# Second layer on eight cores: attention output and feed-forward products as three rounded products each, weights split in halves of a slab

## Chip, cores and metric

The kernel runs on the 8 cores of one Trainium2 chip, one launch, every core the same program on its own 128 of 1024 tokens. The time is the device time in microseconds of the slowest core; lower is better.

## What is computed

Two layers on an input of 1024 tokens by 1024 channels. The first layer (a state-space scan beside a gated delta rule, then a feed-forward part) is not touched. The second, in float32, is

```python
mix = windowed_attention(x, w_qkv, sink, w_o)      # 16 query heads, 4 key heads, window of 128 to each side
x = layer_norm(DEEPNORM_ALPHA * x + mix, g, b)
h = jnp.square(jax.nn.relu(x @ mlp_w1))            # 1024 -> 4096
x = layer_norm(DEEPNORM_ALPHA * x + h @ mlp_w2, g, b)   # 4096 -> 1024
```

## The kernel before

The program is a row of phases; `phase_layer1` is the last and starts when every engine of the core has finished the first layer. A core does its own 128 tokens there, so each weight is used for 128 rows only and all of them (w_k, w_v, w_q, w_o, w1, w2) pass through the core once.

**Loads.** The weights come as slabs of 128 x 4096 floats (2 MB) in the order of `layer1_jobs()`: the second half of k and v (the first half, `w_k`, was loaded by the phase before), two of q, two of o, then w1 and w2 of the feed-forward part by turns, w1 one part ahead (eight parts of 512 hidden channels, one slab of each per part). SyncE issues them into `RW = 6` places of `l_w` (L2398), and from the seventh on each waits until TensorE has used the slab six before it.

**Attention.** TensorE makes k, v and q (L2430, L2436, L2445), then for four groups of heads scores (L2457), transposes of the exponentials (L2468) and the product with v (L2478). VectorE does the softmax's sums and maxima of group g + 1 (L2635 to L2643) while ScalarE does exponentials (L2563) and copies of transposes (L2574). It is one chain of short steps that hands over between three engines.

**Output product and feed-forward part.** TensorE transposes the rows (L2493), ScalarE copies them to `ao_t` (L2582), and the product with w_o is float32 (L2500): 16 matmuls of 128 x 512, each of which stands as two instructions in the trace. After the first normalization (L1851 to L1883) eight transposes (L2506) and one copy (L2588) make `x2_t`. A part of the feed-forward stage is then: 8 float32 matmuls with w1 (L2526), in their middle the four transposes of the part before (L2515); ScalarE's relu (L2594), VectorE's square (L2672), ScalarE's copy of the transposes (L2600); and 8 matmuls with w2 (L2537), which adds up all parts in two banks. The order on every engine is the order of the code.

**The first layer's form.** Its products are already made another way: ScalarE copies a slab of 128 x 2048 to a rounded type (`wh`, float32r, L2164), GpSimd (there) or VectorE (in the input phase, L591) takes the difference to `wl` (L2025), and `product()` (L109 to L111) makes three matmuls of rounded operands, high by high, high by low and low by high, into one sum.

Of the kernel before, what the change touches and what calls it, by code (L numbers as in the profile page):

```python
# [18 lines left out]
F32 = mybir.dt.float32  # L19
# [2288 lines left out]

def phase_layer1(nc, A, mem, out):
# [9 lines left out]
    RW = 6  # L2319
    jobs = layer1_jobs()  # L2320
    with ExitStack() as ctx:
        ph = Phase(nc, ctx, "l1")
        sb, sem = ph.sb, ph.sem
        w = sb("w", [P, RW, L1_SIZE])
        kt, qt = sb("kt", [P, 2, WIN]), sb("qt", [P, HEADS // 2, P])
        vt = sb("vt", [P, NW, GW])
        near, away, far = sb("near", [P, WIN]), sb("away", [P, WIN]), sb("far", [P, WIN])
        shift = sb("shift", [P, 2])
        slope, sink = sb("slope", [P, HEADS]), sb("sink", [P, HEADS])
        prob = sb("prob", [P, 2, REP, WIN])  # L2330
        pt = sb("pt", [P, NW, REP * P])
        top, ntop, lift, esink, den, rec = (sb(n, [P, KV, REP]) for n in ("top", "ntop", "lift", "esink", "den", "rec"))
        ao, ao_t = sb("ao", [P, D]), sb("ao_t", [P, KT, P])
# [4 lines left out]
        x2_t = sb("x2_t", [P, KT, P])  # L2338

        pos, h = (mem["w_k"][:, n * D:(n + 1) * D].rearrange("p (f c) -> p f c", f=2) for n in range(2))  # L2340
        h_t = ao[:, :].rearrange("p (f k c) -> p f k c", f=2, k=HALF // P)
# [3 lines left out]

        s_w = [sem(f"w{n}") for n in range(RW)]
        s_used = sem("used")
        s_sink = sem("sink")
# [27 lines left out]
        def wait_used(eng, n):  # L2376

            kind, s = jobs[n]
            if kind in ("kv", "q"):
                eng.wait_ge(s_proj, 2 + NW if kind == "kv" else 2 + NW + s + 1)  # L2380
            elif kind == "w1":
                eng.wait_ge(s_m1, s + 1)
            else:
                eng.wait_ge(s_used, sum(k in ("o", "w2") for k, _ in jobs[:n + 1]))
# [4 lines left out]
        with nc.Block() as block:  # L2389
            @block.sync  # L2390
            def _(sp):
                def load(n):
                    kind, s = jobs[n]
                    if n >= RW:
                        wait_used(sp, n - RW)
                    src = {"kv": "w_kv", "q": "w_q", "o": "w_o", "w1": "w1_1", "w2": "w2_1"}[kind]
                    cols = slice(L1_SIZE // 2 if kind == "kv" else 0, L1_SIZE)
                    sp.dma_start(w[:, n % RW, cols], A[src][s][:, cols]).then_inc(s_w[n % RW], 16)  # L2398
                load(0)
                load(1)  # L2400
                sp.dma_start(sink[:, :], A["attn_sink"].partition_broadcast(P)).then_inc(s_sink, 16)
                for n in range(2, RW):
                    load(n)
                for b, a in zip(par, ("ln_mix_g1", "ln_mix_b1", "ln_ffn_g1", "ln_ffn_b1")):
                    sp.dma_start(b[:, :], A[a].partition_broadcast(P)).then_inc(s_par, 16)
                for n in range(RW, len(jobs)):
                    load(n)
# [5 lines left out]
            def _(pool):  # L2413
# [4 lines left out]
                for k in range(HEADS):  # L2418
                    pool.memset(slope[:, k:k + 1], 2.0 ** (-8.0 * (k + 1) / HEADS)).then_inc(s_rel, 1)

            @block.tensor
            def _(pe):
                def slab(n):
                    pe.wait_ge(s_w[n % RW], 16 * (n // RW + 1))
                    return w[:, n % RW, :]


# [5 lines left out]
                kv = slab(0)  # L2433
                for t in range(NW):
                    for k in range(KT):
                        last = pe.matmul(ps[:, 2 + t, 0:GW], xt1[:, k, t * P:(t + 1) * P],  # L2436
                                         kv[:, (KT + k) * GW:(KT + k + 1) * GW], start=k == 0, stop=k == KT - 1)
                    last.then_inc(s_proj, 1)

                def queries(s):  # L2440

                    q = slab(1 + s)
                    for j in range(4):
                        for k in range(KT):
                            last = pe.matmul(ps[:, 5 + s, j * P:(j + 1) * P], q[:, k * HALF + j * P:k * HALF + (j + 1) * P],  # L2445
# [43 lines left out]
                for half in range(2):  # L2489
# [4 lines left out]
                    last.then_inc(s_aturn, 1)  # L2494
                for s in range(2):
                    o = slab(3 + s)
                    pe.wait_ge(s_at, s + 1)
                    for k in range(4):
                        for half in range(2):
                            last = pe.matmul(ps[:, half, :], ao_t[:, 4 * s + k, :],  # L2500
                                             o[:, k * D + half * HALF:k * D + (half + 1) * HALF],
                                             start=s == 0 and k == 0, stop=s == 1 and k == 3)
                    last.then_inc(s_used, 1)
# [302 lines left out]
```

## Time and profile before

| | us |
|---|---|
| median of 3 runs (lowest, highest) | 1621.4 (1618.28, 1622.99) |
| the profiled execution | 1623.82 |
| its span on the slowest core (core 1) | 1621.9 |
| spans of the eight cores | 1600.7 to 1621.9 |
| TensorE busy on core 1 | 1382.7 (85%) |
| VectorE / ScalarE / GpSimd busy | 718.9 / 612.9 / 408.5 |
| second layer on core 1 | from 1389.4 to the end |

The page's share of busy time is an average over stages. The part to read is the last 232 us: the chain that ended last lies on TensorE for nearly all of it, and the other three engines and, towards the end, the transfers are idle there for most of the time. In the timelines and chains the first column is the start in us from the span's start, the second the length. An "x16" of TensorE's float32 matmuls counts instructions, two to a matmul.

### The profile page before, as it was taken

The page shows a single profiled execution, that of the slowest core. Times are in us where ns is not written, and L with a number is a line of the kernel's source. Part 1 is how long each engine was busy: PE and PEld are TensorE (multiplying, and loading weights), DVE is VectorE, ACT ScalarE, POOL GpSimd, SP SyncE. Part 2 cuts the span into 40 slices and gives each one's busy share as a digit, 9 for nine tenths or more (in the row PEclk, how much of TensorE's full clock was granted, in tenths as well). Part 3 has the DMA queues.
Part 4 walks back from the last instruction along what each step waited for, and adds up shares of the span by engine and source line. Part 5 has one row for each costly group of instructions (what it writes and reads, how often), then busy time and mean ns, then how long its engine had stood idle before and what let it go on. Part 6 is the DMA issues. An engine that isn't in the chain of part 4 may idle for free. (4 is left out here: it accounts for less than half of the span.)

```text
span 1621.9 us, 19968 instructions; the slowest of 8 cores (1600.7 to 1621.9 us)
## 1 busy us (share of the span) xinstructions
PE 1382.7 (85%) x7674; PEld 1181.5 (73%) x7674; DVE 718.9 (44%) x1535; ACT 612.9 (38%) x1237; POOL 408.5 (25%) x366
## 2 busy tenths in 40 slices
PE   6999988999998587437889986769999998887997
PEld 6999988989998255326778875658898897663443
DVE  3855656555564488453764643242222124241001
ACT  4544345544454245534633424232333332141100
POOL 0000000000000362188652005653555553100000
PEclk9999999777899789557978977989999999897999
DMA  7223434333132600661131125333333340683770
GB/s 230 89 88 88 127 110 128 92 107 114 63 101 69 218 1 1 190 213 48 34 101 57 38 90 196 108 139 107 128 130 130 109 151 1 230 263 104 259 259 13
DMA packets 89469, 191.48 MB, mean 118 GB/s; under 512 B 5016, under 2 KB 67608, under 8 KB 78240
## 3 DMA queue, kind: packets, MB, share of 16 engines
q1 hardware_dynamic: 55456, 166.49, 31.8%
q10 hardware_dynamic: 33920, 23.73, 4.4%
q8 instruction: 61, 1.00, 0.3%
q14 instruction: 32, 0.26, 0.1%
HBM read 164.34 MB, written 25.87 MB: 117 GB/s over the span
## 5 line engine op out<-in xcount | busy, mean ns | idle before, releaser
L645 DVE SCALAR_TENSOR_TENSOR in_cacc<-in_cbuf,in_cw,in_cacc 128x128 f32<-128x128 f32 (+1 forms) x664 | 218.3, 406 | 126.0 <-ACT in_cacc L495 124.0
L109 PE MATMUL ps<-in_xh,in_wh 128*128 128x388 f32 (+3 forms) x752 | 252.6, 338 | 15.9 <-DVE in_wl L583 13.4
L110 PE MATMUL ps<-in_xl,in_wh 128*128 128x388 f32 (+3 forms) x752 | 249.0, 333 | 0.0
L111 PE MATMUL ps<-in_xh,in_wl 128*128 128x388 f32 (+3 forms) x752 | 248.7, 333 | 0.0
L2025 POOL TENSOR_TENSOR l_wl<-l_raw,l_wh 128x2048 fp32r<-128x2048 f32 x40 | 184.8, 4622 | 154.8 <-ACT l_wh L2164 154.8
L109 PEld LDWEIGHTS ps<-in_xh,in_wh 128*128 128x128 f32 (+2 forms) x752 | 148.5, 198 | 16.9 <-DVE in_wl L583 13.4
L110 PEld LDWEIGHTS ps<-in_xl,in_wh 128*128 128x128 f32 (+2 forms) x752 | 148.7, 198 | 0.4
L111 PEld LDWEIGHTS ps<-in_xh,in_wl 128*128 128x128 f32 (+2 forms) x752 | 148.1, 197 | 0.3
L787 POOL MEMSET sd_eps<- 128x1 f32 x1 | 0.1, 98 | 527.4 <-POOLq L293 527.4
L2270 DVE TENSOR_TENSOR xown<-xown_t 128x384 f32<-128x384 f32 x32 | 46.6, 1455 | 194.6 <-ACT xown_t L2194 194.5
L2164 ACT ACTIVATE l_wh<-l_raw 128x2048 fp32r<-128x2048 f32 x40 | 76.4, 1909 | 103.7 <-PE ps L111 96.5
L591 DVE TENSOR_TENSOR in_wl<-in_raw,in_wh 128x2048 fp32r<-128x2048 f32 (+1 forms) x26 | 59.3, 2281 | 73.0 <-ACT in_wh L444 73.0
L109 PE MATMUL ps<-l_mh,l_wh 128*128 128x384 f32 x256 | 86.4, 338 | 2.5 <-DVE l_ml L2258 2.5
L444 ACT ACTIVATE in_wh<-in_raw 128x2048 fp32r<-128x2048 f32 (+1 forms) x26 | 49.5, 1905 | 101.1 <-PE ps L111 100.1
L110 PE MATMUL ps<-l_ml,l_wh 128*128 128x384 f32 x256 | 86.4, 337 | 0.0
L111 PE MATMUL ps<-l_mh,l_wl 128*128 128x384 f32 x256 | 86.3, 337 | 0.0
L1362 PE MATMUL ps<-gd_kqt 128*128 128x128 f32 (+1 forms) x128 | 38.3, 469 | 55.8 <-DMA gd_kqt<-kt 32.6
L1341 POOL TENSOR_TENSOR xt<-gd_low,gd_inv 128x31 f32<-128x31 f32 (+15 forms) x124 | 61.4, 495 | 68.1 <-DVE gd_low L1683 58.3
L109 PE MATMUL ps<-l_wh,l_hh 128*128 128x512 f32 x192 | 76.0, 396 | 0.9 <-DVE l_hl L2263 0.9
L1362 PEld LDWEIGHTS ps<-gd_kqt 128*128 128x128 f32 x128 | 30.0, 294 | 63.0 <-DVE gd_qk L1654 21.1
L110 PE MATMUL ps<-l_wl,l_hh 128*128 128x512 f32 x192 | 75.9, 396 | 0.0
L111 PE MATMUL ps<-l_wh,l_hl 128*128 128x512 f32 x192 | 75.9, 396 | 0.0
(348 smaller groups left out, 2841.0 us busy)
## 6 DMA issues: line engine op xcount, KB each, us to landing
l_raw<-arg_w SPq DMA_DIRECT2D x32, 1024.0 KB, 4.9
l_w<-arg_w SPq DMA_DIRECT2D x16, 2048.0 KB, 10.2
in_raw<-arg_w_in SPq DMA_DIRECT2D x25, 1024.0 KB, 6.8
scr<-in_tok ACTq DMA_DIRECT2D x26, 512.0 KB, 3.4
l_raw<-arg_w_out SPq DMA_DIRECT2D x8, 1024.0 KB, 7.2
gd_ed<-fall SPq DMA_DIRECT2D x8, 704.0 KB, 7.3
gd_kqt<-kt SPq DMA_DIRECT2D x16, 320.0 KB, 5.6
kt<-in_sil ACTq DMA_DIRECT2D x8, 512.0 KB, 5.7
```

The costliest lines, as they stand in the source:

```text
L109: pe.matmul(out, wh, xh, start=first, stop=False)
L110: pe.matmul(out, wh, xl, start=False, stop=False)
L111: return pe.matmul(out, wl, xh, start=False, stop=last)
L444: act.activation(wh[:, u, 0:n], raw[:, u, 0:n], ACT.Copy).then_inc(s_wh, 1)
L591: dve.tensor_tensor(wl[:, u, 0:n], raw[:, u, 0:n], wh[:, u, 0:n].bitcast(F32), ALU.subtract).then_inc(s_wl, 1)
L645: ins = dve.scalar_tensor_tensor(out=out, in0=src, scalar=weight(v, j), in1=out, op0=ALU.mult, op1=ALU.add)
L787: pool.memset(eps[:, :], EPS).then_inc(s_eps, 1)
L1341: pool.tensor_tensor(part, low[:, q, k, rows].unsqueeze(2).broadcast_to([P, n, w]), inv[:, q, k:k + 1, 0:w].broadcast_to([P, n, w]), ALU.m ...
L1362: last = pe.matmul(ps[:, gram_bank(h, m), at:at + n * P], kqt[:, r, i, :], kqt[:, r, i:i + n, :].rearrange("p a i -> p (a i)"), start=True ...
L2025: pool.tensor_tensor(wl[:, n % SPLITS], raw[:, n % RAW], wh[:, n % SPLITS].bitcast(F32), ALU.subtract).then_inc(s_wl, 1)
L2164: act.activation(wh[:, n % SPLITS], raw[:, n % RAW], ACT.Copy).then_inc(s_wh, 1)
L2270: dve.tensor_tensor(sqr[:, f, :], pos[:, f, :], pos[:, f, :], ALU.mult).then_inc(s_sqr, 1)
```

## The change

Only `phase_layer1` changes, with a helper that lists halves of slabs.

- Loads are of half a slab, 128 x 2048 (1 MB), into seven places: six of `l_w` and, as seventh, the buffer `w_k`, which is free after the k product. A place of k, v or q is free after the product; one of the other weights as soon as its low part is made.
- Each half of w_o, w1 and w2 (36 in all, numbered j) is split: ScalarE copies it to `wh[j % 4]`, then the low part `wl[j % 4]` is made by GpSimd for j = 0 to 3 (the four halves of w_o, during attention) and by VectorE for all others. A place of the four is written again once TensorE has used the half four before.
- The transposed rows are split as well: ScalarE copies the high part from PSUM (`aoh`, `x2h`, `hh`), VectorE subtracts it for the low part (`aol`, `x2l`, `hl`).
- Each float32 matmul of w_o, w1 and w2 becomes the three of `product()`. k, v, q and the attention stay as they are.
- The square moves from VectorE to ScalarE (relu, then square). A square root on ScalarE ahead of the normalization loads its table there. The x2 transposes are handed on in two halves.

```diff
-    RW = 6
+    PIECE = L1_SIZE // 2
+    RAW, SPLITS = 7, 4
+    BY_POOL = tuple(range(4))
...
+        def rest(eng, j, done):
+            m = WHOLE + j
+            eng.wait_ge(s_wh, j + 1)
+            eng.tensor_tensor(wl[:, j % SPLITS], slot(m), wh[:, j % SPLITS].bitcast(F32), ALU.subtract).then_inc(done, 1)
...
             @block.sync
+                    if m == RAW - 1:
+                        sp.wait_ge(s_proj, 2)
+                    elif m >= RAW:
+                        wait_free(sp, m - RAW)
...
             @block.gpsimd
+                for j in BY_POOL:
+                    rest(pool, j, s_wl_pool)
...
             @block.tensor
+                def rows_times(kind, s, bank, hi, lo, first, last):
+                    for half in range(2):
+                        m = pieces.index((kind, s, half))
+                        wait_split(pe, m)
+                        high, low = wh[:, (m - WHOLE) % SPLITS], wl[:, (m - WHOLE) % SPLITS]
+                        for k in range(2):
+                            for n in range(2):
+                                c = slice(k * D + n * HALF, k * D + (n + 1) * HALF)
+                                ins = product(pe, ps[:, bank + n, :], hi[:, 2 * half + k, :], lo[:, 2 * half + k, :], high[:, c], low[:, c],
+                                              first and half == 0 and k == 0, last and half == 1 and k == 1)
+                        ins.then_inc(s_used, 1)
...
             @block.scalar
+                def split(j):
...
+                    wait_raw(act, m)
+                    if j >= SPLITS:
+                        wait_used(act, m - SPLITS)
+                    act.activation(wh[:, j % SPLITS], slot(m), ACT.Copy).then_inc(s_wh, 1)
                 exponentials(0)
                 for g in range(KV):
                     turned_out(g)
                     if g + 1 < KV:
                         exponentials(g + 1)
+                    split(g)
...
+                act.activation(ln1.dev[:, 0:1], eps[:, 0:1], ACT.Sqrt).then_inc(s_root, 1)
+                for j in range(4, 8):
+                    split(j)
...
                 for s in range(L1_PARTS):
+                    relu(s)
+                    if s >= 1:
+                        split(4 * s + 7)
+                    split(4 * s + 8)
+                    split(4 * s + 9)
                     act.wait_ge(s_hturn, s + 1)
...
+                    act.activation(hh[:, s % 2], ps[:, 6 + s % 2, :].rearrange("p (k c) -> p k c", c=P), ACT.Copy
                                    ).then_inc(s_ht, 1)
-                    if s + 1 < L1_PARTS:
-                        relu(s + 1)
+                    split(4 * s + 10)
...
             @block.vector
+                low_rows(0)
+                low_rows(1)
+                rest(dve, 4, s_wl_dve)
+                rest(dve, 5, s_wl_dve)
...
+                low_x(0)
+                low_x(1)
+                rest(dve, 6, s_wl_dve)
+                rest(dve, 7, s_wl_dve)
                 for s in range(L1_PARTS):
+                    if s >= 1:
+                        rest(dve, 4 * s + 7, s_wl_dve)
+                    if s < L1_PARTS - 1:
+                        rest(dve, 4 * s + 8, s_wl_dve)
+                    low_hidden(s)
+                    if s < L1_PARTS - 1:
+                        rest(dve, 4 * s + 9, s_wl_dve)
+                    if s < L1_PARTS - 1:
+                        rest(dve, 4 * s + 10, s_wl_dve)
```

Two places show what now stands between what. On ScalarE, groups 1 and 2 of the attention (L2574 before and L2626 now copy transposes, L2563 and L2615 are the exponentials); before:

```order
L2574 ACTIVATE l_pt<-ps 128x512 x3
L2563 ACTIVATE l_prob,l_den<-l_prob,l_ntop 128x384 x4
L2566 ACTIVATE l_esink<-l_lift 128x4
L2574 ACTIVATE l_pt<-ps 128x512 x3
L2563 ACTIVATE l_prob,l_den<-l_prob,l_ntop 128x384 x4
L2566 ACTIVATE l_esink<-l_lift 128x4
L2574 ACTIVATE l_pt<-ps 128x512 x3
```

and now, with L2635 the copy of a half slab:

```order
L2626 ACTIVATE l_pt<-ps 128x512 x3
L2615 ACTIVATE l_prob,l_den<-l_prob,l_ntop 128x384 x4
L2618 ACTIVATE l_esink<-l_lift 128x4
L2635 ACTIVATE l_wh<-l_w 128x2048
L2626 ACTIVATE l_pt<-ps 128x512 x3
L2615 ACTIVATE l_prob,l_den<-l_prob,l_ntop 128x384 x4
L2618 ACTIVATE l_esink<-l_lift 128x4
L2635 ACTIVATE l_wh<-w_k 128x2048
L2626 ACTIVATE l_pt<-ps 128x512 x3
```

A copy of 128 x 2048 now stands between the exponentials of one group and the transposes' copies of the same group. On VectorE, the feed-forward stage before is eight squares (L2672) between the two normalizations:

```order
L1879 TENSOR_TENSOR mix<-mix 128x1024
L1883 TENSOR_TENSOR mix<-mix 128x1024
L2672 TENSOR_TENSOR w_k<-w_k 128x512 x8
L1851 SCALAR_TENSOR_TENSOR mix<-mix,ps 128x1024
L1857 BN_STATS l_ln_stats<-mix 128x6 x2
```

and now its first parts are (L2429 is a low part of weights, L2745 that of x2, L2750 that of the hidden rows):

```order
L1883 TENSOR_TENSOR mix<-mix 128x1024
L2745 TENSOR_TENSOR l_x2l<-ps,l_x2h 128x512 x2
L2429 TENSOR_TENSOR l_wl<-l_w,l_wh 128x2048 x2
L2429 TENSOR_TENSOR l_wl<-w_k,l_wh 128x2048
L2750 TENSOR_TENSOR l_aol<-ps,l_aoh 128x512
L2429 TENSOR_TENSOR l_wl<-l_w,l_wh 128x2048 x4
L2750 TENSOR_TENSOR l_aol<-ps,l_aoh 128x512
L2429 TENSOR_TENSOR l_wl<-l_w,l_wh 128x2048 x2
```

Four subtractions of 128 x 2048 now stand between two low parts of hidden rows, where the squares stood alone.

## Rows read from the trace of the kernel before

**Rows 1.** The chain that ended last, core 1, its last 232 us

```profile
1389.47 12.23 PE ps L2430 x32
...
1466.47 14.68 PE ps L2500 x32
...
1481.17 1.23 DVE mix L1851
...
1484.03 1.28 ACT L1863
...
1489.93 1.98 PE ps L2506 x8
...
1493.01 13.36 PE ps L2526 x24
...
1510.24 6.87 PE ps L2537 x16
...
1520.54 0.44 PE ps L2515 x4
...
1524.41 6.87 PE ps L2537 x16
...
1602.62 0.61 ACT l_ao L2600
...
1610.44 1.23 DVE mix L1851
```

**Rows 2.** Timeline of TensorE, first layer: first of 36 rounded 128 x 512, and the next after them

```profile
1252.52 0.39 PE L109 MATMUL ps<-l_wh,l_hh 128*128 128x512 f32 x1
...
1260.92 0.33 PE L109 MATMUL ps<-l_mh,l_wh 128*128 128x384 f32 x1
```

**Rows 3.** Groups by line and shape (busy us, mean ns | idle before): weight splits elsewhere

```profile
L2164 ACT ACTIVATE l_wh<-l_raw 128x2048 fp32r<-128x2048 f32 x29 | 55.4, 1909 | 71.0 <-PE ps L111 71.0
...
L591 DVE TENSOR_TENSOR in_wl<-in_raw,in_wh 128x2048 fp32r<-128x2048 f32 x25 | 57.3, 2291 | 72.7 <-ACT in_wh L444 72.7
```

**Rows 4.** Windows on core 1 (stretch, length, busy by engine, granted clock, DMA share, GB/s)

```profile
1130.00:1360.00 230.00, 230.00 (x1155) 207.38 (x1154) 54.72 (x57) 75.36 (x82) 123.64 (x27) 1.00 0.34 120
1395.00:1425.00 30.00, 29.31 (x162) 23.79 (x160) 2.13 (x4) 2.73 (x6) 0.00 (x0) 1.00 1.01 344
1505.00:1575.00 70.00, 70.00 (x180) 31.97 (x179) 3.46 (x5) 5.97 (x10) 0.00 (x0) 1.00 0.85 297
```

**Rows 5.** Timeline of ScalarE and VectorE in the attention (idle time before, in brackets)

```profile
1443.55 1.08 ACT L2574 ACTIVATE l_pt<-ps 128x512 f32<-128x512 f32 x2 [2.90 <-PE ps L2468]
...
1451.84 1.09 ACT L2574 ACTIVATE l_pt<-ps 128x512 f32<-128x512 f32 x2 [1.86 <-PE ps L2468]
...
1459.37 0.60 ACT L2574 ACTIVATE l_pt<-ps 128x512 f32<-128x512 f32 x1 [1.11 <-PE ps L2468]
...
1455.26 0.16 DVE L2640 TENSOR_TENSOR l_top<-l_top,l_sink 128x4 f32<-128x4 f32 x1
```

**Rows 6.** Timeline of GpSimd and VectorE in the first layer, the same 5 us

```profile
1071.79 4.60 POOL L2025 TENSOR_TENSOR l_wl<-l_raw,l_wh 128x2048 fp32r<-128x2048 f32 x1 [3.57 <-ACT l_wh L2164]
...
1072.56 1.22 DVE L1851 SCALAR_TENSOR_TENSOR mix<-mix,ps 128x1024 f32<-128x1024 f32 x1 [26.01 <-PE ps L111]
...
1075.91 0.50 DVE L1869 SCALAR_TENSOR_TENSOR l_ln_off<-l_ln_mv,l_ln_rstd 128x1 f32<-128x1 f32 x1
```

**Rows 7.** Window on core 7, the start of its second layer

```profile
1395.00:1425.00 30.00, 26.63 (x179) 21.32 (x177) 10.42 (x22) 9.85 (x25) 0.00 (x0) 1.00 1.01 291
```

**Rows 8.** The chain that ended last on core 0, two pieces

```profile
1382.01 12.10 PE ps L2430 x32
...
1464.86 15.03 PE ps L2500 x32
```

**Rows 9.** Windows in the input phase, core 1

```profile
380.00:440.00 60.00, 60.00 (x363) 59.94 (x362) 27.13 (x75) 20.30 (x52) 0.00 (x0) 0.81 0.25 80
```

**Rows 10.** The same window on core 2

```profile
380.00:440.00 60.00, 60.00 (x419) 59.95 (x418) 38.49 (x100) 32.18 (x67) 0.00 (x0) 1.00 0.25 81
```

More of the change, by code:

```diff
@@ L2494, in _ @@
                     last.then_inc(s_aturn, 1)
-                for s in range(2):
[L2496 to L2503, printed above, removed]
+                def rows_times(kind, s, bank, hi, lo, first, last):
+                    for half in range(2):
+                        m = pieces.index((kind, s, half))
[7 more added lines that the diff above has]
+                        ins.then_inc(s_used, 1)
+                for s in range(2):
+                    pe.wait_ge(s_al, s + 1)
+                    rows_times("o", s, 0, aoh[:, 4 * s:4 * s + 4, :], aol[:, 4 * s:4 * s + 4, :], s == 0, s == 1)
                 pe.wait_ge(ln1.s_done, 1)
@@ L2516, in turn_hidden, with hidden @@
                     last.then_inc(s_hturn, 1)
[L2518 to L2520 removed]
+                def hidden(s):
                     if s >= 2:
                         pe.wait_ge(s_pos, s - 1)
[L2523 to L2528 removed]
@@ L2530, in second @@
-                def second(n, s):
-                    w2 = slab(n)
+                    for half in range(2):
+                        m = pieces.index(("w1", s, half))
+                        wait_split(pe, m)
+                        high, low = wh[:, (m - WHOLE) % SPLITS], wl[:, (m - WHOLE) % SPLITS]
+                        for k in range(4):
+                            if s == 0 and k == 0:
+                                pe.wait_ge(s_xl, half + 1)
+                            if half == 0 and k == 2 and s >= 1:
+                                turn_hidden(s - 1)
+                            c = slice(k * HALF, (k + 1) * HALF)
+                            last = product(pe, ps[:, 4 + s % 2, :], x2h[:, 4 * half + k, :], x2l[:, 4 * half + k, :], high[:, c], low[:, c],
+                                           half == 0 and k == 0, half == 1 and k == 3)
+                        last.then_inc((s_w1, s_m1)[half], 1)
@@ L2532, in second @@
+                def second(s):
                     if s == L1_PARTS - 1:
                         turn_hidden(s)
-                    pe.wait_ge(s_ht, s + 1)
-                    for k in range(4):
-                        for half in range(2):
-                            last = pe.matmul(ps[:, 2 + half, :], h_t[:, s % 2, k, :],
-                                             w2[:, k * D + half * HALF:k * D + (half + 1) * HALF],
-                                             start=s == 0 and k == 0, stop=s == L1_PARTS - 1 and k == 3)
```

154 lines of the change are left out of this document (94 added, 60 removed).

## The prediction

> **What bounds the kernel now.** I read the profile's page first: TensorE is busy 85% of the span, but that mean covers stages of different kinds. Then the chain that ended last. Its last stretch [rows 1] is what the change touches: the output product from 1466.47 to 1481.17, the first normalization and transposes to 1493.01, and the feed-forward stage to 1610.44, which is 117.4 us of TensorE without a gap. One part of that stage takes 14.17 us (from the product with w2 at 1510.24 to the next at 1524.41), and 13.73 of it is float32 matmuls: 16 instructions take 6.87 us, so one matmul of 128 x 512, two instructions, costs 0.859 us. The first 24 instructions took 13.36 us instead of 10.30, so 3.06 us is start-up after the pause. Next I read the windows [rows 4]: in the stage the granted clock is 1.00 (2.4 GHz), VectorE and ScalarE are busy for 5% and 9% of 70 us, and the transfers run at 297 GB/s with a busy share of 0.85. So TensorE is the limit there, and the transfers are next.
>
> **TensorE's new products.** The same form runs in the first layer [rows 2]: 36 rounded matmuls of 128 x 512 in 8.40 us, 0.2333 us each, at a granted clock of 1.00 [rows 4]. Three cost 0.700 us against 0.859. A part becomes 48 x 0.2333 + 0.44 (the transposes, unchanged, [rows 1]) = 11.64 us, 2.53 less.
>
> **Does the rest keep up in a part?** ScalarE has four copies of a half slab at 1.91 us [rows 3] and three operations of 128 x 512 at 0.61 [rows 1]: 9.5 us. VectorE has four subtractions at 2.29 [rows 3] and one of 128 x 512 out of PSUM, taken as 0.65 from the 1.22 of a 128 x 1024 one [rows 6]: 9.8 us. Both are under 11.64, but the orders are fixed, so I wrote one part out from the moment at which w1 of part s is done. ScalarE: relu and square to 1.3, copy of the second half of the next w1 to 3.25, next copy to 5.2, one that waits for TensorE's use of a place to 7.55, the hidden rows to 8.25, the last copy (from 8.9, when a place is free) to 10.8. VectorE: low part of that w1 half to 5.55, next to 7.85, hidden rows to 8.95, then to 11.25 and 13.55. TensorE needs the w1 half at 8.84 and the hidden rows at 11.64. The least spare is thus 3.3 and 2.7 us, and TensorE goes through. Only in the first part the queue is full when the stage starts, and the hidden rows come some 0.6 us late. At the end, after the last transposes, the copy of 0.61 and now also the subtraction of 0.65 lie open: with hand-overs 1.4.
>
> The stage: 8 x 11.64 = 93.1, start-up 3.06 as before, 0.6 and 1.4: 98.2 us, against 117.4. **-19.2.**
>
> **Transfers.** TensorE now uses a half slab (1.049 MB) every 2.91 us, which is 360 GB/s. Core 1 got 344 GB/s when all its transfer engines were full [rows 4], 3.05 us a half. When the stage starts, eleven halves are in the core or under way, 21 are to come, so the transfers fall behind by 21 x 0.14 = 2.9 us in all. A load starts when the half seven before it has its low part, 3.3 us ahead of that one's use; it must be in when its own copy starts, 8.4 us ahead of use: 7 x 2.91 + 3.3 - 8.4 = 15.3 us. That covers 3.05 + 2.9 with nine to spare: cost zero, and the price without the cover is the first rival. The Trainium skill (HBM Reference, Specifications) gives about 358 GB/s to a core when both of a pair stream; by it a half takes 2.93 us and the sum is the same, while the trace shows less than that on both cores cited, 344 and 291 [rows 4, 7].
>
> **Output product.** 48 x 0.2333 = 11.2 us. It took 14.70 for 13.73 of matmuls; I keep the 0.97 of slow clock: 12.2. **-2.5.** The four low parts come from GpSimd in time: it ends the last about 1471, and TensorE needs it 8.4 us after its start.
>
> **Between the products.** The square root's table (1.28 us at 1484.03, [rows 1]) is loaded earlier, where ScalarE waits. From the first transpose to the first w1 product was 3.08 us (1489.93 to 1493.01); in halves it is 0.99 + 0.61 + 0.65 + hand-overs = 2.4. **-2.0.** Queued ahead of the normalization are two subtractions on VectorE, done about 9.8 us after the product begins (5.6 until the second half is used, 1.91, 2.29) of its 12.2, and on ScalarE the copy of j = 7, which ends 1.95 us after the product, before the deviation is due at 2.86: both covered by one to two us.
>
> **Attention**, where the change costs. ScalarE's copy j = 0 falls into a pause of 2.90 us, j = 1 into 1.86, j = 2 into 1.11 [rows 5]: nothing, 0.1 and 0.8 us. GpSimd's subtractions follow for 4.60 us each, and here a row speaks against the change [rows 6]: while GpSimd subtracted (1071.79 to 1076.39), an operation of VectorE with both inputs in SBUF and one element per partition, begun at 1075.91, ended at 1076.41; the one with an input in PSUM, at 1072.56, took its plain 1.22. The maximum of four elements (L2640) has both inputs in SBUF. ScalarE's pause began at 1449.98, so copy j = 1 ends at 1451.9 and GpSimd's at 1456.5; L2640, at 1455.26 [rows 5], waits 1.3 us, and 0.2 more comes from the group before, likewise reckoned. Together 2.4; in the last group ScalarE's later copies have short pauses that give back some 0.5: 1.9. The low part of the rows adds 0.65. **+2.6**; the bounds are 0.7 (if nothing waits) and 5.
>
> **Sum**: 2.6 - 2.5 - 2.0 - 19.2 = -21.1 us. Against the profiled execution that is 1623.8 - 21.1 = 1602.7; this execution lay 2.4 over the median, so **1600.3**.
>
> **Rivals.**
> 1. *The feed falls short.* All cores will ask for 360 GB/s at once. Core 7 got 291 in its start [rows 7]: 3.60 us a half, 21 x 0.69 = 14.5 us behind, and with a half's own 3.6 and some latency 3 to 5 us over the 15.3: 1604.8. For it: that row; against it: 344 on core 1, and 297 at a share of 0.85 would be 349 when full [rows 4].
> 2. *The slow clock reaches the attention.* On core 0 the way from the k product to the output product took 82.85 us, on core 1 77.00 [rows 8, 1], the same work. I put this down to TensorE's clock at its lower level (1.2 GHz) after pauses, of which the start-up of 3.06 us behind the normalization is another case, and the change lengthens pauses there. If the core that ends last falls so: +5.9, 1606.2.
> 3. *The clock is held down in the dense products.* In the input phase, which uses the same three products, core 1 was granted 0.81 and did 363 matmuls in 60 us, core 2 at 1.00 419 [rows 9, 10]: a factor of 1.154. With it a part takes 13.4 us, the stage 14.3 more, the output product 1.7 more: 1616.3. Against it: 1.00 over 230 us of the same products in the first layer [rows 4]. The Trainium skill (TensorE: Matmul & The Clock Gate, Part 1) states that a whole die goes to 13/16 of the clock once three of its cores run dense matmuls, by which this would be the rule; the trace has 0.81 on core 1 while core 2 of the same die has 1.00, and no such fall in the first layer's products.
> 4. *Slower: the ring of four runs dry.* If copy, subtraction and product of some half stand in line once per part, because a wait on ScalarE for a used place or a late load holds the copies queued behind it, each part shows 1.91 + 2.29 = 4.2 us of waiting: 8 x 4.2 = 33.6, 1633.9. It decides from 21.1 / 8 = 2.6 us of visible waiting a part, which takes a delay of 5.3 us in the step with the least spare, 2.7. Against it: the written-out part.
>
> **How the numbers follow.** Forecast 0.53, rival 1 0.16, rival 2 0.20, rival 3 0.06, rival 4 0.05. 0.3% (4.9 us) is about what a measurement of this kernel can tell from no change, so up to 1616.5 counts as faster: the forecast, the first two rivals and half of the third, 0.92; same 0.03; slower 0.05. The range: down to 1594, with the attention's lower bound (-1.9), no start-up (-3) and a spread of the runs; up to 1612, rivals 1 and 2 together and a little. It leaves out rivals 3 and 4 and a tail.
>
> **What would show it.** A part of 11.6 us between w2 products, matmuls at 0.233 us; TensorE's waits for VectorE's low parts under 1 us a part, and ScalarE's for loads near zero; L2640's successor ending with a GpSimd subtraction; the output product starting some 2.6 us later after the k product; no table load between the products. It is wrong if the granted clock in the stage is under 1.00, if ScalarE's copies wait for transfers in the later parts, or if a part is over 12 us for another reason.

## The result and the profile after

| | before | after |
|---|---|---|
| median of the runs, us | 1620.36 (8 runs, 1615.96 to 1623.29) | 1607.39 (8 runs, 1598.10 to 1685.97) |
| ratio after to before | | 0.9897, 95% interval 0.9867 to 0.9928 |
| profiled execution, us | 1623.82 | 1599.03 |
| span of the slowest core, us | 1621.9 (core 1) | 1597.3 (core 2) |
| TensorE / VectorE / ScalarE busy, us | 1382.7 / 718.9 / 612.9 | 1353.3 / 795.1 / 683.7 |

Two of the eight runs after were disturbed (1654.73 and 1685.97) and stand in the median but not in the ratio, which therefore counts: 1.03% faster, 16.7 us of 1620.36, where the forecast had 21.1. Read stage by stage on the cores that ended last, core 1 before against core 2 after, the picture is this:

| stage | before | after | difference | forecast |
|---|---|---|---|---|
| k product to output product | 77.00 | 81.59 | +4.6 | +2.6 |
| output product | 14.70 | 13.20 | -1.5 | -2.5 |
| normalization and x2 transposes | 11.84 | 10.09 | -1.75 | -2.0 |
| feed-forward stage | 117.43 | 97.40 | -20.0 | -19.2 |
| sum | | | -18.7 | -21.1 |

The last normalization is unchanged (7.3 us). The rest of the 24.8 us between the two profiled executions is no effect of the change: core 2 began its k product at 1383.54 and core 1 at 1389.47 [rows 1], behind work that is the same in both. The table is that of two cores; the median of the eight, from the k product to the end of the last normalization, went from 226.4 to 211.2 us, 15.2 less.

The chain that ended last, core 2 (start, length; L2473 is the k product, L2524 the products with v, L2567 the transposes of the hidden rows, L109 to L111 the rounded products), answers to [rows 1]:

```profile
1383.54 12.26 PE ps L2473 x32
...
1449.37 1.15 DVE l_top L2715
...
1457.48 5.38 PE ps L2524 x24
...
1465.13 0.79 PE ps L109
1465.92 0.43 PE ps L110
...
1478.33 1.23 DVE mix L1851
...
1481.21 0.30 ACT l_ln_dev L1863
...
1488.42 0.77 PE ps L109
1489.19 0.43 PE ps L110
...
1521.31 0.44 PE ps L2567 x4
...
1532.94 0.44 PE ps L2567 x4
...
1585.82 1.23 DVE mix L1851
```

A part of the feed-forward stage is 11.63 us (1521.31 to 1532.94). No table load stands between the normalization's steps. But two things stand out: the products with v take 5.38 us in the last group, and both product stages begin with matmuls of 0.43 us instead of 0.23. The timeline of the attention's last two groups on core 2 shows where that begins (in brackets the idle time before and what ended it):

```profile
1445.96 4.54 POOL L2429 TENSOR_TENSOR l_wl<-w_k,l_wh 128x2048 fp32r<-128x2048 f32 x1 [4.78 <-ACT l_wh L2635]
...
1447.94 2.89 PE L2524 MATMUL ps<-l_vt,l_pt 128*128 128x64 f32 x24 [0.69 <-ACT l_pt L2626]
1449.37 1.14 DVE L2715 TENSOR_TENSOR l_top<-l_top,l_sink 128x4 f32<-128x4 f32 x1
...
1453.25 1.89 ACT L2635 ACTIVATE l_wh<-l_w 128x2048 fp32r<-128x2048 f32 x1
...
1453.30 1.97 PE L2514 MATMUL ps<-ident,l_prob 128*128 128x128 f32 x8 [2.47 <-ACT l_prob L2615]
...
1455.05 1.05 ACT L2626 ACTIVATE l_pt<-ps 128x512 f32<-128x512 f32 x2
...
1455.67 1.12 PE L2514 MATMUL ps<-ident,l_prob 128*128 128x128 f32 x4 [0.40 <-ACT l_pt L2626]
```

The maximum of four elements (L2715, L2640 before) takes 1.14 us and ends 0.01 after GpSimd's subtraction; in [rows 5] it took 0.16. TensorE waits 2.47 us, and its transposes then run at half speed: 1.97 us for eight, which took 1.09 in the groups before. ScalarE's copy j = 2 (1.89 us) holds back the copies of the transposes behind it, and TensorE waits once more, 0.40 us, between two transposes. The windows (stretch, length, busy time of TensorE, its weight loads, VectorE, ScalarE, GpSimd, granted clock, DMA share, GB/s) say the same, and the last row answers to [rows 4]:

```profile
1430.00:1445.00 15.00, 13.35 (x80) 10.04 (x80) 7.80 (x18) 10.65 (x25) 4.54 (x1) 1.00 0.26 88
1450.00:1455.00 5.00, 2.53 (x16) 2.26 (x15) 1.76 (x8) 4.25 (x10) 0.49 (x1) 0.68 0.65 208
1455.00:1465.00 10.00, 8.47 (x38) 7.27 (x36) 1.04 (x2) 4.49 (x7) 9.01 (x2) 0.50 0.32 106
...
1540.00:1560.00 20.00, 20.00 (x92) 16.19 (x91) 16.74 (x9) 15.93 (x12) 0.00 (x0) 1.00 0.99 343
```

The granted clock falls from 1.00 to 0.50 (1.2 GHz) in TensorE's wait and stays there through the products with v, the transposes of the rows and the first nine or so matmuls of the output product. Before, core 1 had a wait of 1.49 us at the same place, with the same fall and an earlier return; its TensorE in the last group:

```profile
1458.21 2.92 PE L2468 MATMUL ps<-ident,l_prob 128*128 128x128 f32 x12 [1.49 <-ACT l_prob L2563]
1461.82 2.94 PE L2478 MATMUL ps<-l_vt,l_pt 128*128 128x64 f32 x24 [0.69 <-ACT l_pt L2574]
```

Here 2.92 us for twelve transposes is the lower level, and 2.94 for the products with v the upper one again. Five other cores had the same wait of 1.49 or 1.50 us before, and products with v of 2.89 us behind it. These products are a good gauge of the clock: before they took 5.38 us in the last group on two cores of eight (0 and 5), after on all eight.

The eight are of two kinds. On cores 2, 4, 5 and 7 it is as shown. On cores 0, 1, 3 and 6 the clock fell earlier (3.73 to 3.82 us for the products with v in the second group), as it had on cores 0 and 5 before (3.79 and 3.76). There the maximum took its 0.16 us in every group, the pause ahead of the last transposes was only 0.44 to 0.58 us, and the last products took 5.38 all the same. Core 0 after, second and last group:

```profile
1432.34 3.78 PE L2524 MATMUL ps<-l_vt,l_pt 128*128 128x64 f32 x24 [0.69 <-ACT l_pt L2626]
...
1448.53 1.97 PE L2514 MATMUL ps<-ident,l_prob 128*128 128x128 f32 x8 [0.53 <-ACT l_prob L2615]
1450.91 1.12 PE L2514 MATMUL ps<-ident,l_prob 128*128 128x128 f32 x4 [0.40 <-ACT l_pt L2626]
1452.71 5.38 PE L2524 MATMUL ps<-l_vt,l_pt 128*128 128x64 f32 x24 [0.69 <-ACT l_pt L2626]
```

In the feed-forward stage the transfers are full (0.99, 343 GB/s), yet the waits of that stage, 1490 to 1585 (us in all, times, longest), name no transfer:

```profile
DVE l_wl L2429 <- ACT l_wh L2635: 14.9, 7, 5.9
ACT xt L2662 <- PE ps L111: 12.8, 7, 7.9
ACT l_wh L2635 <- PE ps L111: 9.1, 12, 0.8
...
PE ps L109 <- DVE l_aol L2750: 1.4, 1, 1.4
```

TensorE waits once, 1.4 us at the end; ScalarE waits for TensorE, and VectorE for ScalarE.

### The profile page after: what moved, and what is told of

Same layout as the page of the kernel before. It is cut to its first block and busy times, and to the rows that moved or that the text cites. A ratio compares the mean times of both kernels' runs of the same rounds, so it can differ in the third digit from the quotient of the medians.

```text
span 1597.3 us, 20398 instructions; the slowest of 8 cores (1585.3 to 1597.3 us)
## 1 busy us (share of the span) xinstructions
PE 1353.3 (85%) x7818; PEld 1203.0 (75%) x7818; DVE 795.1 (50%) x1571; ACT 683.7 (43%) x1283; POOL 425.3 (27%) x370
## 5 line engine op out<-in xcount | busy, mean ns | idle before, releaser
L109 PE MATMUL ps<-in_xh,in_wh 128*128 128x388 f32 (+3 forms) x752 | 247.1, 331 | 15.0 <-DVE in_wl L583 12.5
L111 PE MATMUL ps<-in_xh,in_wl 128*128 128x388 f32 (+3 forms) x752 | 243.1, 325 | 0.0
L110 PE MATMUL ps<-in_xl,in_wh 128*128 128x388 f32 (+3 forms) x752 | 243.0, 325 | 0.0
L109 PEld LDWEIGHTS ps<-in_xh,in_wh 128*128 128x128 f32 (+2 forms) x752 | 142.3, 189 | 16.0 <-DVE in_wl L583 12.5
L110 PEld LDWEIGHTS ps<-in_xl,in_wh 128*128 128x128 f32 (+2 forms) x752 | 142.8, 190 | 0.4
L111 PEld LDWEIGHTS ps<-in_xh,in_wl 128*128 128x128 f32 (+2 forms) x752 | 141.7, 188 | 0.3
L109 PE MATMUL ps<-l_mh,l_wh 128*128 128x384 f32 x256 | 86.4, 338 | 2.5 <-DVE l_ml L2258 2.5
L111 PE MATMUL ps<-l_mh,l_wl 128*128 128x384 f32 x256 | 86.3, 337 | 0.0
L109 PE MATMUL ps<-l_wh,l_hh 128*128 128x512 f32 x192 | 76.0, 396 | 0.9 <-DVE l_hl L2263 0.9
L111 PE MATMUL ps<-l_wh,l_hl 128*128 128x512 f32 x192 | 75.9, 396 | 0.0
```

The source lines that it names most:

```text
L109: pe.matmul(out, wh, xh, start=first, stop=False)
L110: pe.matmul(out, wh, xl, start=False, stop=False)
L111: return pe.matmul(out, wl, xh, start=False, stop=last)
```

## The experiments

Times between kernels differ by chip and run by more than the effects sought, so each kernel is read by its own trace. Three measures serve: from the k product to the end of the last normalization (median of the eight cores); the **way** from the k product to the output product; and, for the attention alone, the **last stretch**: from the second scores product (when all q are there) to the first matmul of the output product. The last stretch is worked out from the start of those two rows; in the changed kernel's trace it is 40.26 us on cores 2, 4, 5, 7, and 42.4 to 42.9 on the others, where the clock fell in the second group too. In the kernel before it was 35.2 us on five cores, 35.63 on core 1, and 41.6 on cores 0 and 5.

**GpSimd's part to VectorE.**

```diff
-    BY_POOL = tuple(range(4))
+    BY_POOL = ()
...
                     output(g)
+                    if g in (1, 2):
+                        rest(dve, g - 1, s_wl_dve)
...
+                rest(dve, 2, s_wl_dve)
+                rest(dve, 3, s_wl_dve)
                 rest(dve, 4, s_wl_dve)
```

> The changed kernel, but the four low parts of w_o are made by VectorE in its pauses (two behind the outputs of groups 1 and 2 of the attention, two behind the low part of the rows) instead of GpSimd. In the changed kernel the way from the k product to the output product is 82.74 us (median of eight cores; 76.78 before), and the maximum of four elements took 1.14 us in the last group against 0.16 in the others, while GpSimd subtracted. Theory A (that wait is what lengthens the pause, and the lower clock of TensorE in the last group follows from the longer pause): the maximum takes 0.16 us in every group, and the way shortens by 1 us, or by 3 to 4 us if the last group's products with v (5.38 us against 2.89) come back to the upper clock: 79 to 81.7. Theory B (ScalarE's copies of 1.90 us are what lengthens it): the maximum takes 0.16 us and the way stays at 82 to 83.5, with the last group's products still at 5.4 us. Against both: VectorE's own subtractions of 2.29 us do not fit its pauses, and the way is over 84 us.

Measured: 82.27 us from the k product to the output product, with two values: 80.6 to 80.9 on cores 0, 3, 5 and 6, 83.6 to 84.0 on the others. The timeline of core 0:

```profile
1442.61 0.16 DVE L2715 TENSOR_TENSOR l_top<-l_top,l_sink 128x4 f32<-128x4 f32 x1
...
1445.57 1.97 PE L2514 MATMUL ps<-ident,l_prob 128*128 128x128 f32 x8 [1.49 <-ACT l_prob L2615]
1447.94 1.12 PE L2514 MATMUL ps<-ident,l_prob 128*128 128x128 f32 x4 [0.41 <-ACT l_pt L2626]
1449.75 5.38 PE L2524 MATMUL ps<-l_vt,l_pt 128*128 128x64 f32 x24 [0.69 <-ACT l_pt L2626]
```

The wait for GpSimd is gone (0.16 us) and the pause is 1.49 us as before, a gain of 1.0 us on the last stretch (39.28 against 40.26), as theory A had it. That holds for cores 0, 3, 5 and 6. On the other four the last stretch is 42.4 to 42.8 us, as long as in the changed kernel, where the maximum had not waited on such cores either; so the median gained only 0.5 us and lies in theory B's range. The clock is still at its lower level in the last group on all cores, and the wait for ScalarE (0.41) between the transposes is still there.

**ScalarE's copy j = 2 later.** On top of that:

```diff
                         exponentials(g + 1)
-                    split(g)
+                    for j in ((0,), (1,), (), (2, 3))[g]:
+                        split(j)
```

> As the kernel with VectorE in the pauses, and ScalarE's copy j = 2 is taken out of group 2 (pause of 1.11 us in the kernel before) and stands behind the last group's transposes instead. Theory B (the copies of 1.90 us fill ScalarE's pauses and hold back the copies of the transposes queued behind them): the way from the k product to the output product shortens by 0.8 us against the kernel with VectorE in the pauses, and by more (up to 3.5 us) if the clock of the last group comes back with it. Theory A (only GpSimd's hold on the port): no change against that kernel, within 0.3 us.

Three cores of eight (2, 4, 7) kept the upper clock in the products with v, and they show what that is worth: 201.5 to 203.6 us from the k product to the end, against 209.1 to 221.8 on the other five. Core 4:

```profile
1455.08 2.92 PE L2514 MATMUL ps<-ident,l_prob 128*128 128x128 f32 x12 [1.50 <-ACT l_prob L2615]
1458.68 2.89 PE L2524 MATMUL ps<-l_vt,l_pt 128*128 128x64 f32 x24 [0.69 <-ACT l_pt L2626]
```

This is the picture of before. The pause is the same 1.5 us as in the last kernel, the wait between the transposes is gone, and the last stretch is 35.88 us, 3.4 less than the 39.28 with it: the copy j = 2 alone is enough to keep the clock down in the last group. The five other cores did not have that pause: there the clock had fallen in an earlier group, and the pause ahead of the last transposes was 0.51 to 0.68 us. Core 3:

```profile
1441.64 3.76 PE L2524 MATMUL ps<-l_vt,l_pt 128*128 128x64 f32 x24 [0.69 <-ACT l_pt L2626]
...
1457.82 2.92 PE L2514 MATMUL ps<-ident,l_prob 128*128 128x128 f32 x12 [0.56 <-ACT l_prob L2615]
1461.43 5.38 PE L2524 MATMUL ps<-l_vt,l_pt 128*128 128x64 f32 x24 [0.69 <-ACT l_pt L2626]
```

The median of the way was 81.38 us, 0.9 less than with VectorE in the pauses, as theory B had it. With the two copies set apart (j = 2 behind the last group's transposes, j = 3 behind the copies of the rows) it was again mixed:

```diff
-                    for j in ((0,), (1,), (), (2, 3))[g]:
+                    for j in ((0,), (1,), (), (2,))[g]:
...
-                for j in range(4, 8):
+                for j in range(3, 8):
```

> The low parts of w_o on VectorE in its pauses, ScalarE's copy j = 2 behind the last group's transposes and j = 3 behind the copies of the rows; no added matmuls. With j = 2 and j = 3 both behind the last group's transposes three cores of eight kept the upper clock in the last group (way to the output product about 76 to 77.5 us), and there the two copies, 3.60 us, held back the copy of the rows by about 1 us. If TensorE's pause ahead of the last group decides (1.5 us there against 2.47 in the changed kernel), again some cores keep the upper clock and some do not, and those that keep it are at 75 to 76.5 us; those that do not at 80 to 83.

Four cores (0, 1, 3, 4) had 2.89 to 2.94 us in the last group and a way of 77.3 to 79.6 us, longer than the 75 to 76.5 expected; on cores 0 and 3 the clock had fallen in the second group and come back. The other four had fallen there too and had 5.38 in the last group, and 83.4 to 83.5 (80 to 83 expected). Moving the copies thus cures the last group on the cores whose clock was up until then, and not the earlier fall, which the kernel before has as well.

**No split in the attention.** The output product float32 as before, the feed-forward products rounded:

```diff
-    WHOLE = sum(kind in ("kv", "q") for kind, _, _ in pieces)
+    WHOLE = sum(kind in ("kv", "q", "o") for kind, _, _ in pieces)
...
-                    split(g)
...
-                    rows_times("o", s, 0, aoh[:, 4 * s:4 * s + 4, :], aol[:, 4 * s:4 * s + 4, :], s == 0, s == 1)
+                                ins = pe.matmul(ps[:, n, :], ao_t[:, 4 * s + 2 * half + k, :],
```

> The changed kernel with the output product left as before, float32, so that no weight is split during the attention; the feed-forward products stay as three rounded products. In the changed kernel the last group's products with v take 5.38 us on all eight cores, against 2.89 in the groups before; in the kernel before that was so on two cores of eight. Theory (the splits during the attention lengthen TensorE's pause there, and TensorE's lower clock follows): 2.89 us in the last group on most cores, the way from the k product to the output product from 82.74 us back to some 76.8, the output product from 13.39 to some 14.0, the rest unchanged (between the products 10.1, feed-forward 97.5): from the k product to the end some 206 us against 211.2. Rival (the longer way has nothing to do with the splits, it comes from the loads of half slabs or from the states of the cores): 5.38 us on most cores, the way stays at 82 us, and this kernel is slower by 1 us.

The way was 76.83 us, the output product 14.44, between the products 10.10, and the last group's products with v took 5.38 us on one core only: the theory, not the rival. (The rows lie in the first two blocks of `pt` here, since a buffer of their own would need 4096 bytes a partition and 1088 are left.) From the k product to the end it was 205.8 to 208.6 on six cores, so that without the split of w_o the kernel was 3 to 5 us faster than the changed one. On cores 2 and 3 the feed-forward stage took 108.4 and 108.5 us; the windows of core 3, then core 4, show the forecast's third rival at work there (a part took 13.13 us on core 3, where the rival had 13.4):

```profile
1540.00:1560.00 20.00, 20.00 (x80) 16.71 (x79) 14.86 (x8) 13.88 (x13) 0.00 (x0) 0.81 0.99 340
```

```profile
1540.00:1560.00 20.00, 20.00 (x92) 16.21 (x91) 16.79 (x9) 15.91 (x12) 0.00 (x0) 1.00 0.99 337
```

**Holding the clock by work.** The changed kernel with matmuls in TensorE's pauses, and nothing else altered:

```diff
+                def keep_on(n, cols=WIN, bank=7):
+                    for k in range(n):
+                        pe.matmul(ps[:, bank, 0:cols], ident[:, :], near[:, 0:cols], start=True, stop=True)
...
                         scores(g + 1)
+                    keep_on((1, 0, 0, 3)[g])
                     turn(g)
+                    keep_on(1, 256)
                     values(g)
...
+                keep_on(11)
                 pe.wait_ge(ln1.s_done, 1)
...
                         last.then_inc(s_xturn, 1)
+                keep_on(1, 256, 5)
```

> The changed kernel plus float32 matmuls on TensorE whose result nobody reads, in its pauses: one of 128 x 384 ahead of the first group's transposes, three ahead of the last group's, one of 128 x 256 between transposes and products with v in each group, eleven behind the output product and one behind the transposes of x2. ScalarE, VectorE, GpSimd and the transfers have the same work as in the changed kernel. Theory C (the lower clock of TensorE follows its own pauses and is what costs here): the products with v take 2.89 us in every group on all cores, the first ten products of the output product 0.23 instead of 0.43 us, and the feed-forward stage starts with 0.23 instead of 0.43; the way to the output product 82.74 - 3.5 = 79 us, the output product 11.3, the feed-forward stage 97.5 - 2.3 = 95.2, together 6 to 8 us less than 211.2. Rival (the pauses themselves cost, the clock is a sign and not the price, or another thing than a pause lowers it): the same slow products as in the changed kernel, and up to 2 us more where the added matmuls stand in the way.

2.89 us in every group on all eight cores, 203.2 us from the k product to the end: 8.0 less. Core 0, last group (L2529 are the added matmuls, two instructions each):

```profile
1446.89 2.15 PE L2529 MATMUL ps<-l_near,ident 128*128 128x384 f32 x6
1449.53 1.09 PE L2514 MATMUL ps<-ident,l_prob 128*128 128x128 f32 x8 [0.48 <-ACT l_prob L2622]
1451.90 0.66 PE L2514 MATMUL ps<-ident,l_prob 128*128 128x128 f32 x4 [1.28 <-ACT l_pt L2633]
...
1453.24 2.89 PE L2524 MATMUL ps<-l_vt,l_pt 128*128 128x64 f32 x24 [0.25 <-ACT l_pt L2633]
...
1457.99 0.50 PE L109 MATMUL ps<-l_wh,l_aoh 128*128 128x512 f32 x1 [0.61 <-DVE l_aol L2746]
```

The output product is 11.5 us, the feed-forward stage 95.4. The wait for ScalarE's copy j = 2 is now plain: 1.28 us between two transposes, 0.25 elsewhere. ScalarE, VectorE and GpSimd had the same work, so the 8.0 us are what the clock gives back, less whatever the added matmuls cost.

**What the splits cost by themselves.** With the added matmuls, three kernels take the attention's price apart: the one with VectorE in the pauses, the one with the output product float32, and the last one of the copies, which is the best version. Their edits are those shown, put together; ahead of the last group they have two added matmuls instead of three, and since TensorE still waited 0.48 us behind three, the third costs nothing in the comparison:

```diff
-                    keep_on((1, 0, 0, 3)[g])
+                    keep_on((1, 0, 0, 2)[g])
```

> With the added matmuls that keep TensorE's clock up, and w_o's low parts on VectorE in its pauses; ScalarE's copies stay where the change has them. It splits what is left of the attention's price with the clock held up: 79.35 us from the k product to the output product with the change's own order, 76.24 with VectorE in the pauses and ScalarE's copies j = 2 and 3 moved behind. Theory A (GpSimd's hold on the port costs 1.0 us): 78.3 us here, and the other 2.1 us belong to ScalarE's copies. Theory B (ScalarE's copies cost it all; the maximum of VectorE that waited for GpSimd had room): 79.3 us. Theory C (the port alone): 76.3 us.

> Output product float32 as before, feed-forward as three rounded products, and the added matmuls that keep TensorE's clock up (two ahead of the last group). It gives the attention without any split and with the clock up, so what the splits cost by themselves. By the forecast's own sum (+2.6 us for them, of which 0.7 is the low part of the rows) the way to the output product is 79.35 - 2.6 = 76.7 us; the output product 13.75 us without its slow start, between the products 9.65, feed-forward 95.4: in all some 203 us, 3 us more than the best version with the splits (200.2). If the way is 75 us or less, the splits cost more than the forecast had them; the output product as float32 is then about as good as split.

> The kernel with VectorE in the pauses and the two later copies put behind, plus the added matmuls in TensorE's pauses (two instead of three ahead of the last group). Theory C and theories A and B together: upper clock in all groups on all cores, way to the output product 75 to 76.5 us, output product 11.3, between the products 10.1, feed-forward 95.2: from the k product to the end 199 to 201 us against 211.2 in the changed kernel. If the clock does not follow the pauses, it is like the kernel without the added matmuls, or up to 2 us longer.

The first two ran on a chip where the products at the start of the second layer were granted 0.86 to 0.98 (1405 to 1425, cores 0, 2, 4 and 6), so their ways (79.87 and 78.22 us) hold more than the attention, and none of the theories can be told by them. The last stretch is free of that, and agrees from core to core within 0.05 us:

| kernel, clock held | last stretch, us | step |
|---|---|---|
| output product float32, no split | 34.17 | |
| all splits, VectorE in the pauses, copies j = 2 and 3 behind | 34.90 | +0.73: low part of the rows |
| copies where the change has them | 35.93 | +1.03: ScalarE's copies |
| low parts on GpSimd, the change's own order | 36.90 | +0.97: the shared port |
| for comparison, clock not held: changed kernel | 40.26 (42.8) | +3.4 (+5.9): the clock |

Of the theories for VectorE in the pauses, A's 1.0 us for the port holds; ScalarE's copies are 1.03 us instead of its 2.1, and the rest of the 3.1 us to be split lay ahead of the last stretch. Last stretch and output product together show what the split of w_o is worth: 34.17 + 14.04 = 48.21 us as float32 (the product's time on six cores), 36.90 + 11.50 = 48.40 in the change's own order, 34.90 + 11.50 = 46.40 with the three cures. So even with the clock held this part of the change gains nothing in its own order, and 1.8 us in the best one.

The version with all three cures took 200.2 us from the k product to the end on all cores together (median; 198.4 to 200.4), within the 199 to 201 expected.

**What stands behind TensorE.**

```diff
-                                ins = product(pe, ps[:, bank + n, :], hi[:, 2 * half + k, :], lo[:, 2 * half + k, :], high[:, c], low[:, c],
+                                ins = product_high(pe, ps[:, bank + n, :], hi[:, 2 * half + k, :], lo[:, 2 * half + k, :], high[:, c], low[:, c],
```

> The changed kernel without the two products that have a low part: only high by high is computed in the output product and the feed-forward stage, so TensorE's work in a part falls from 11.2 + 0.44 us to 3.7 + 0.44, while loads, copies and subtractions stay. It shows what stands next behind TensorE, and how far. Theory F (the feed is next: with the transfer engines full it was 336 to 354 GB/s, 2.1 MB per slab, 4.19 MB per part): a part takes 11.8 to 12.5 us, as long as before within 0.8, and ScalarE waits for transfers. Theory S (ScalarE and VectorE are next, 4 copies of 1.90 + 3 of 0.61 and 4 subtractions of 2.29 + 0.70): a part takes 9.5 to 10.5 us and the stage is shorter by some 10 us. Theory T (nothing else is near: TensorE's products set the part): a part of 5 to 8 us.

On core 1 the starts of the transposes in the timeline are 10.29, 8.96, 9.85, 10.09, 12.28, 11.82 and 9.95 us apart, the stage 85.3 us. So first theory S (VectorE: 4 x 2.29 + 0.70 = 9.86), then theory F in the fifth and sixth interval. Its waits, 1510 to 1570, and a window:

```profile
PE ps L2317 <- DVE l_wl L2434: 10.3, 14, 1.1
...
ACT l_wh L2640 <- DMA l_w<-arg_w: 7.9, 9, 1.4
...
ACT l_wh L2640 <- DMA w_k<-arg_w: 2.1, 2, 1.3
```

```profile
1540.00:1560.00 20.00, 11.70 (x32) 7.15 (x32) 14.93 (x8) 14.81 (x11) 0.00 (x0) 0.74 1.00 351
```

At 351 GB/s a part's 4.19 MB would take 11.9 us. TensorE's 11.63 us is already shorter than that: by this estimate the changed kernel lives on the halves that are in when the stage starts, and with a third of TensorE's products the stage is only 12 us shorter.

**The best version in time.** Changed kernel and best version on one chip, then the best version on another:

> The changed kernel itself once more, beside the version with all three cures, on one chip and in the same rounds as the kernel before: 0.986 to 0.993 of the time before (its first measurement gave 0.9897). From the k product to the end some 211 us (median of the cores), products with v of 5.38 us in the last group on most cores.

> VectorE in the pauses, the two later copies put behind, and the added matmuls. From the k product to the end 200.2 us against 211.2 in the changed kernel (median of the cores), so 11 us less than the changed kernel in time, 0.7%: 0.980 to 0.986 of the time before. Rival (the earlier end of the second layer is given back, since the first layer or the slowest core sets the time): within 0.2% of the changed kernel.

> The version with VectorE in the pauses, the two later copies put behind and the added matmuls, once more, on whatever chip comes. On a chip where the cores are granted 1.00 in the feed-forward stage it takes 200 us from the k product to the end (211.2 in the changed kernel's first trace, 226.4 before), so 26 us less than before: 0.981 to 0.986 of the time before. On a chip where four cores are granted 0.81 for a part of that stage, as in the last rounds (100.55 us on cores 0 to 3 against 95.4 on the others, in the changed kernel 102.6 against 97.5), those cores are 5 us longer and the ratio is 0.984 to 0.990, if the kernel before keeps its full clock there.

On the first chip the medians were 1651.6 us before (11 runs), 1628.6 changed (8) and 1612.7 best (6); the changed kernel's ratio is 0.9823 (0.9713 to 0.9934), and for the best version no interval was to be had. On the second the best version took 1601.4 against 1627.1, ratio 0.9825 (0.9765 to 0.9885), with 200.1 us from the k product to the end on every core within 0.3. On the second chip it is faster than the kernel before by that interval; on the first every one of its six runs lies below every one of the eleven before. Against the changed kernel the traces show 11 us (211.2 and 200.2) on the first comparison of stages. On the chip that ran both, the changed kernel's ratio lies below the 0.986 to 0.993 expected, and neither trace kept its expectation: the changed kernel took 217.5 us from the k product to the end and the best version 204.3, 13.2 less (medians of the cores); on cores 0 to 3 the best version's feed-forward stage was 100.5 us instead of 95.4. In time that chip shows 15.9 between the medians, without an interval.

## Why the prediction was right, and which terms were off

- **The sign and the place.** The forecast said -21.1 us, nearly all from the feed-forward stage; -16.7 by the ratio and -18.7 by the stages of the two last cores came, within the range.
- **A part of 11.64 us** was 11.63. The written-out orders of ScalarE and VectorE held: TensorE waited for no low part between parts. The stage came out 0.8 shorter (97.4 for 98.2), because the start-up, kept at 3.06 us, was 2.0: ten rounded matmuls at 0.43 instead of 0.23. With the clock held, the stage is 95.4.
- **Transfers at cost zero** held. From 1510 to 1550 the eight cores got 320 to 348 GB/s at a share of 0.98 to 1.01, and no copy waited for a load on any core. (The Trainium skill, HBM Reference, Specifications, gives 358; the cores stay 3 to 11% under it in these windows.)
- **Attention, +2.6: the term that was mis-sized.** What it counted (port, copies, low part of the rows) came to 0.97 + 1.03 + 0.73 = 2.73 us with the clock held. That this is so near to 2.6 is in part luck: the port was 0.97 for 1.5, and ScalarE's copies 1.03 for 0.4 net. The step that failed is the one left out of the sum: that TensorE's clock stays as it was. It cost 3.36 us on core 2 (40.26 - 36.90), where core 1 before had paid 35.63 - 34.17 = 1.46 for clock and waits that the added matmuls remove; 2.73 + 3.36 - 1.46 = 4.6, the measured difference.
- **The second rival** named this and gave it 0.20, as a case of the core that ends last. It was the rule: all eight cores were at the lower level in the last group. Besides core 0 against core 1, the row to read was the pause of 1.49 us ahead of the last transposes on core 1 itself: the clock had already fallen there and came back only in time for the products with v (2.94 us). A wait of 0.41 us behind that pause, for ScalarE's copy j = 2, was enough to lose it (4 cores of 4 with VectorE in the pauses).
- **Output product, -2.5**, was -1.5 for the same reason: 13.20 us, of which 1.7 is slow clock (11.5 when held), where 0.97 had been kept from before.
- **Between the products, -2.0**, was -1.75: table load gone, 0.2 us more from the first transpose to the first product than reckoned (2.61 for 2.4).
- **The third rival** (0.81 in the dense products) did not come in the first trace, but is real: the stage took 10.5 us more on two cores in one run and 5.1 more on four in others.
- **The fourth**, the ring run dry, is refuted by the waits: 1.4 us once, none per part.

## What to carry to other kernels

Work put into the pauses of other engines is free only if it adds no wait of TensorE: price the added wait with what runs at half clock behind it (here 3.4 us and 1.7 more in the next product), not with its own length (2.0 us for the port and the copies). Here a few matmuls that nobody reads, put into TensorE's pauses, held the clock, and with the clock held small costs of order and ports become readable to 0.1 us. When the bound engine gets faster, compare its new pace with the next two at once: here TensorE at 11.63 us a part, the feed at some 11.9, VectorE at 9.86.

## What the runs showed of the hardware that was not expected

- Whether the clock was back for the last products with v went by a short second wait. Take the cores whose clock was up until the pause ahead of the last transposes. Where that pause was 1.5 us and the transposes then ran without a wait, the products took 2.89 to 2.94 us on all of 16 cores (six before, five with the output product float32, three and two with the copies moved). Where the pause was 1.5 or 2.5 us and a wait of 0.4 us stood between the transposes, they took 5.38 on all of 17 (four changed and two more on the other chip, four with VectorE in the pauses, seven with high by high alone). A pause of 2.5 us without the second wait was not run, and why the clock falls in an earlier group on some cores, on two already in the kernel before, stays open.
- The granted clock of 0.81 in the feed-forward stage went by the die on one chip, where windows of 10 us had 0.81 to 1.00 on cores 0 to 3. In the changed kernel's trace there, core 2, then core 5, in the same 10 us of their spans:

```profile
1510.00:1520.00 10.00, 10.00 (x42) 8.35 (x41) 9.40 (x6) 6.84 (x6) 0.00 (x0) 0.81 0.98 296
```

```profile
1510.00:1520.00 10.00, 10.00 (x46) 7.94 (x45) 10.00 (x7) 8.97 (x8) 0.00 (x0) 1.00 0.83 273
```

All four cores of the first die took 102.5 to 103.0 us for the stage, those of the second 96.9 to 98.0. The Trainium skill (TensorE: Matmul & The Clock Gate, Part 1) has such a level for a die whose cores run dense matmuls together; here the second die ran the same products at 1.00, and in the first trace both did; with the output product float32, cores 2 and 3 had 0.81 from 1540 to 1560 and cores 0 and 1 of the same die 1.00. What decides between them stays open.
